# Latent attention with heads in two groups, and another order of work at the end of the first recurrent mixer

**Profiler page.** The page is one execution under the profiler, slowest core; times in us unless marked ns, Lnnn a source line. Parts: engine busy times, 40 slices in busy tenths (PEclk is TensorE's granted clock), DMA queues, the critical chain, the costliest instruction groups (busy, mean ns, idle before and its releaser), DMA issues.

```text
span 1267.9 us, 21520 instructions
## 1 busy us (share of the span) xinstructions
PE 1207.0 (95%) x8116; PEld 1116.1 (88%) x8118; DVE 902.1 (71%) x1716; ACT 677.0 (53%) x1182; POOL 3.5 (0%) x9
## 2 busy tenths in 40 slices
PE   6999969999999888999999999999999999999995
PEld 6999958999998756899999899999899889999984
DVE  7977967878778746688787775665679677556564
ACT  6754535655556644475565554444458555444462
POOL 0000000000000000000000000000000000000000
PEclk9999979999999978999999999999999999999998
DMA  8544222654555412255445465445454145554440
GB/s 353 202 150 150 100 83 106 236 188 172 194 197 181 170 50 100 100 195 198 172 180 198 150 249 195 169 181 198 149 200 149 52 175 201 197 192 167 186 150 34
DMA packets 20440, 211.48 MB, mean 167 GB/s; under 512 B 2401, under 2 KB 2401, under 8 KB 3361
## 3 DMA queue, kind: packets, MB, share of 16 engines
q1 hardware_dynamic: 20016, 208.90, 44.5%
q0 software_dynamic: 368, 1.84, 0.4%
HBM read 209.68 MB, written 1.05 MB: 166 GB/s over the span
## 4 chain that ended last, share of the span: by engine, by line
PE 89%; DVE 6%; ACT 4%; issue 1%; DMA 1%; ACTq 0%; SPq 0%; DVEq 0%
PE ps L330 27%; PE ps L331 26%; PE ps L332 26%; PE ps L335 9%; DVE w_lo L1342 1%; ACT arena L876 1%; ACT arena L926 1%; ACT w_hi L876 1%; DMA vec<-in_vectors 1%; DVE h_lo L1418 0%; PE ps L699 0%; DVE x L1412 0%; ACT h_hi L876 0%; DVE arena L1453 0%; PE ps L536 0%
## 5 line engine op out<-in xcount | busy, mean ns | idle before, releaser
L1342 DVE TENSOR_TENSOR w_lo<-raw,w_hi 128x1024 fp32r<-128x1024 f32 (+1 forms) x390 | 448.9, 1167 | 75.4 <-ACT w_hi L876 74.9
L330 PE MATMUL ps<-h_hi,w_hi 128*128 128x256 f32 x1608 | 455.9, 284 | 3.5 <-DVE h_lo L1418 3.5
L332 PE MATMUL ps<-h_hi,w_lo 128*128 128x256 f32 x1608 | 455.0, 283 | 0.0
L331 PE MATMUL ps<-h_lo,w_hi 128*128 128x256 f32 x1608 | 454.9, 283 | 0.0
L876 ACT ACTIVATE w_hi<-raw 128x1024 fp32r<-128x1024 f32 (+1 forms) x390 | 383.5, 1009 | 39.2 <-PE ps L332 37.9
L330 PEld LDWEIGHTS ps<-h_hi,w_hi 128*128 128x128 f32 x1608 | 308.2, 192 | 7.6 <-issue 4.5
L331 PEld LDWEIGHTS ps<-h_lo,w_hi 128*128 128x128 f32 x1608 | 308.3, 192 | 3.0
L332 PEld LDWEIGHTS ps<-h_hi,w_lo 128*128 128x128 f32 x1608 | 308.2, 192 | 0.0
L330 PE MATMUL ps<-w_hi,y_hi 128*128 128x512 f32 (+2 forms) x550 | 213.9, 389 | 6.8 <-DVE y_lo L1685 3.8
L331 PE MATMUL ps<-w_lo,y_hi 128*128 128x512 f32 (+2 forms) x550 | 211.1, 384 | 0.0
L332 PE MATMUL ps<-w_hi,y_lo 128*128 128x512 f32 (+2 forms) x550 | 210.0, 382 | 0.0
(11 more groups left out here) (272 smaller groups left out, 981.6 us busy)
## 6 DMA issues: line engine op xcount, KB each, us to landing
raw<-in_stream SPq DMA_DIRECT2D x130, 1536.0 KB, 6.5
x<-in_x SPq DMA_DIRECT2D x1, 1024.0 KB, 4.9
arena<-in_mem SPq DMA_DIRECT2D x1, 1024.0 KB, 11.9
x<-in_x POOLq DMA_DIRECT2D x1, 1024.0 KB, 5.8
out<-arena SPq DMA_DIRECT2D x4, 256.0 KB, 2.5
vec<-in_vectors SPq DMA_DIRECT2D x1, 893.0 KB, 6.6
arena<-in_final POOLq DMA_DIRECT2D x1, 512.0 KB, 3.8
arena<-in_masks SPq DMA_DIRECT2D x1, 352.0 KB, 12.0
```

The costliest lines, as they stand in the source:

```text
L330: pe.matmul(o, lh, rh, start=start, stop=False, skip_group_check=True)
L331: pe.matmul(o, lh, rl, start=False, stop=False, skip_group_check=True)
L332: return pe.matmul(o, ll, rh, start=False, stop=stop, skip_group_check=True)
L1342: dve.tensor_tensor(w_lo[:, s, a], raw[:, s, a], w_hi[:, s, a], ALU.subtract).then_inc(s_lo, 1)
```

**Timings so far.**

| what | value |
|---|---|
| median of three runs | 1269.7 us |
| the profiled execution, its own time | 1269.67 us |
| its span in the trace | 1267.9 us |
| TensorE busy | 1207.0 us (95%) |
| VectorE busy | 902.1 us (71%) |
| ScalarE busy | 677.0 us (53%) |
| DMA, mean over the span | 167 GB/s |
| chain that ended last | TensorE 89%, VectorE 6%, ScalarE 4% |
| TensorE busy from 160 to 170 us, clock granted | 3.62 of 10 us, 0.82 |
| TensorE busy from 170 to 180 us, clock granted | 7.20 of 10 us, 0.50 |
| TensorE busy from 440 to 450 us, clock granted | 6.71 of 10 us, 0.83 |

**Task.**

```python
# layer 0: z = h @ hg_w_in; per head of 6 (width 128), o is the gated linear recurrence over q, k, v
o = rms_norm(o, onorm_g) * jax.nn.silu(gate)

# layer 1: z = h @ mla_w_in, split into cq (384), ckv (256), kpe (64) and the memory's queries (256)
q  = (rms_norm(cq, qa_g) @ w_uq).reshape(B, S, 6, 192)
kv = (rms_norm(ckv, kva_g) @ w_ukv).reshape(B, S, 6, 256)
k_nope, v = kv[..., :128], kv[..., 128:]
k = rms_norm(concatenate([k_nope, broadcast(kpe)], -1), kn_g)
q = rms_norm(q, qn_g)
q, k = rope on the last 64 columns of each
y = causal softmax attention(q, k, v)

# both layers
m = memory_attention(z[..., -256:], rms_norm(mem, mem_norm_g), w_mem_kv, mem_q_norm_g, mem_k_norm_g)
x = x + concatenate([y, m], -1) @ w_out
x = x + conv_ffn(rms_norm(x, ffn_norm_g), ...)
```

**Change tried.** At the end of the recurrent mixer the gate's two units are cut into halves, three of which are multiplied beside levels 4, 5 and 6 and the last behind the recurrence's output. ScalarE squares that output in PSUM with a sum per head (`accum_out`); VectorE gates it from PSUM to SBUF in two halves of three heads. The scores of the attention to the memory move from ahead of the output projection to behind its first row, and the keys of the second memory (`mem_keys(1)`) to its seventh row; the projection begins with its first head ready, not with all six.

In the latent mixer `cq` and `ckv` are transposed as they are, between the input products; their factors are applied by ScalarE when it takes the products with `U_UQ` and `U_UKV` from PSUM. The heads' statistics and rotation are made in two groups (queries 0 to 3 with keys 0 and 1, then the rest); the gains of the rotated columns are multiplied into the rotation table once. The keys and values of heads 4 and 5, the memory's queries and a weight unit's split move on ScalarE behind the first two key diagonals. Twelve matmuls without use (`warm(12)`) ahead of the loop are left out, and `head_S` issues the three matmuls over 128 rows before the three over 64.

```diff
             def beside_memory(l):
                 def ready(k):
-                    if l == 1 and k == 1:
-                        pe.wait_ge(sem("y_ready"), KT + HEADS)
-                        ma_scores(1)
-                    if k == 3 + l:
+                    if k == 1:
+                        pe.wait_ge(sem("y_ready"), KT * l + HEADS)
+                        ma_scores(l)
+                    if k == 4:
                         ma_transposes(l)
                     if k == 5:
                         ma_output(l)
-                    pe.wait_ge(sem("y_ready"), KT * l + (max(k + 1, HEADS) if l == 0 else k + 1))
+                    if l == 0 and k == 6:
+                        mem_keys(1)
+                    pe.wait_ge(sem("y_ready"), KT * l + k + 1)
...
             for l in range(LEVELS):
                 level(l)
-                if l >= len(HG_UNITS):
+                if l in (4, 5):
+                    if l == 4:
+                        pe.wait_ge(s_evac, EV[HG_UNITS[2]])
+                    m = rows(U_G, 0, 384, (4, 5), h_hi, h_lo, part=(4 * (l - 4), 4 * (l - 3)))
+                    if l == 5:
+                        m.then_inc(s_used, 1)
+                elif l == 6:
+                    pe.wait_ge(s_evac, EV[HG_UNITS[3]])
+                    rows(U_G + 1, 0, 384, (6, 7), h_hi, h_lo, part=(0, 4))
+                if l >= 4:
                     continue
...
-            m.then_inc(sem("hg_o_ready"), 1)
-            pe.wait_ge(s_evac, EV[U_G + 1])
-            mem_keys(1)
+                m.then_inc(sem("hg_o_ready"), 1)
+            rows(U_G + 1, 0, 384, (6, 7), h_hi, h_lo, part=(4, KT)).then_inc(s_used, 1)
+            pe.wait_ge(s_evac, EV[U_G])
             ma_queries(0)
-            pe.wait_ge(sem("mkT_done"), 2)
-            ma_scores(0)
-            pe.wait_ge(sem("ho_done"), T)
             for h in range(HEADS):
+                if h == 2:
+                    pe.wait_ge(s_evac, EV[U_G + 1])
+                if h % 3 == 0:
+                    pe.wait_ge(sem("ho_done"), h // 3 + 1)
                 for t in range(T):
-                    m = pe.transpose(ps[:, h // 2, (h % 2) * S + t * P:(h % 2) * S + (t + 1) * P],
+                    m = pe.transpose(ps[:, YT_BANK[h // 2], (h % 2) * S + t * P:(h % 2) * S + (t + 1) * P],
                                      ho[:, t, h * P:(h + 1) * P], ident)
                 if h % 2:
...
+            def c_transposes(i0, i1):
+                for i in range(i0, i1):
+                    src = cq[:, :, i * P:(i + 1) * P] if i < 3 else ckv[:, :, (i - 3) * P:(i - 2) * P]
+                    b, col = ((6, 0), (6, S), (7, 0), (1, 0), (1, S))[i]
+                    for t in range(T):
+                        m = pe.transpose(ps[:, b, col + t * P:col + (t + 1) * P], src[:, t, :], ident)
+                    if i in (1, 2, 4):
+                        m.then_inc(sem("cT_ready"), 1)
             rows(U_MLA, 0, 384, (1, 2), h_hi, h_lo, norm=2).then_inc(s_used, 1)
             rows(U_MLA + 1, 0, 320, (3, 4), h_hi, h_lo).then_inc(s_used, 1)
+            pe.wait_ge(s_evac, EV[U_MLA])
+            c_transposes(0, 3)
             rows(U_MLA + 2, 0, MEM_W, (5, 0), h_hi, h_lo).then_inc(s_used, 1)
-            pe.wait_ge(sem("c_done"), 1)
-            for i in range(5):
-                src = cq[:, :, i * P:(i + 1) * P] if i < 3 else ckv[:, :, (i - 3) * P:(i - 2) * P]
-                b = (6, 6, 7, 7, 1)[i]
-                for t in range(T):
-                    m = pe.transpose(ps[:, b, (i % 2) * S + t * P:(i % 2) * S + (t + 1) * P], src[:, t, :], ident)
-                if i % 2 or i == 4:
-                    m.then_inc(sem("cT_ready"), 1)
+            pe.wait_ge(s_evac, EV[U_MLA + 1])
+            c_transposes(3, 5)
+            ckv_hi, ckv_lo = y_hi[:, 3:5, :], y_lo[:, 3:5, :]
+            pe.wait_ge(sem("cT_done"), 2)
+            rows(U_UQ, 0, 384, (2, 3), y_hi, y_lo, 3, 768).then_inc(sem("uq_ready"), 1)
+            rows(U_UQ, 384, 384, (4, 6), y_hi, y_lo, 3, 768).then_inc(s_used, 1)
             pe.wait_ge(sem("cT_done"), 3)
+            rows(U_UKV, 0, 512, (7, 1), ckv_hi, ckv_lo, 2, 1536).then_inc(sem("ukv_ready"), 1)
             pe.wait_ge(s_evac, EV[U_MLA + 2])
...
-            rows(U_UQ, 0, 384, (1, 2), y_hi, y_lo, 3, 768).then_inc(sem("uq_ready"), 1)
-            rows(U_UQ, 384, 384, (3, 4), y_hi, y_lo, 3, 768).then_inc(s_used, 1)
-            rows(U_UQ + 1, 0, 384, (5, 6), y_hi, y_lo, 3, 384).then_inc(s_used, 1)
-            for j, b in enumerate(((7, 0), (1, 2), (3, 4))):
-                if j:
-                    pe.wait_ge(s_evac, EV[U_UQ])
-                m = rows(U_UKV, 512 * j, 512, b, y_hi[:, 3:5, :], y_lo[:, 3:5, :], 2, 1536)
-                m.then_inc(sem("ukv_ready") if j < 2 else s_used, 1)
-            pe.wait_ge(s_evac, EV[U_UKV])
+            rows(U_UQ + 1, 0, 384, (5, 0), y_hi, y_lo, 3, 384).then_inc(s_used, 1)
+            pe.wait_ge(s_evac, EV[U_UQ])
+            rows(U_UKV, 512, 512, (2, 3), ckv_hi, ckv_lo, 2, 1536).then_inc(sem("ukv_ready"), 1)
+            pe.wait_ge(sem("k_sums"), 1)
+            rows(U_UKV, 1024, 512, (7, 1), ckv_hi, ckv_lo, 2, 1536).then_inc(s_used, 1)
             ma_queries(1)
-            pe.wait_ge(sem("q_done"), 1)
-            pe.wait_ge(sem("ma_qT_done"), 2)
-            warm(12)
+            pe.wait_ge(s_evac, EV[U_UQ + 1])
+            pe.wait_ge(sem("group_done"), 1)
...
                     pe.wait_ge(sem("mla_sm_done"), h - 1)
-                for n, (t, s_) in enumerate(((0, 0), (1, 1), (1, 0))):
-                    o = ps[:, h % 2, n * P:(n + 1) * P]
-                    tt, ss = slice(t * P, t * P + P), slice(s_ * P, s_ * P + P)
-                    full(o, r[:, 0, tt], r[:, 2, ss], True, False)
-                    m = full(o, r[0:ROPE, 1, tt], r[0:ROPE, 3, ss], False, True)
+                if h == 1:
+                    pe.wait_ge(s_evac, EV[U_UKV])
+                for part, (w, a, b) in enumerate(((P, 0, 2), (ROPE, 1, 3))):
+                    for n, (t, s_) in enumerate(((0, 0), (1, 1), (1, 0))):
+                        tt, ss = slice(t * P, t * P + P), slice(s_ * P, s_ * P + P)
+                        m = full(ps[:, h % 2, n * P:(n + 1) * P], r[0:w, a, tt], r[0:w, b, ss],
+                                 part == n == 0, part == 1)
...
-            for n in range(2):
-                u = U_G + n
-                act.wait_ge(s_used, u + 1)
+            def gate(n):
+                act.wait_ge(s_used, U_G + n + 1)
                 for t in range(T):
                     m = act.activation(hg[:, t, n * 384:(n + 1) * 384], ps[:, 4 + 2 * n + t, 0:384], ACT.Silu)
                 evac.inc(m)
+            gate(0)
+            for t in range(T):
+                act.wait_ge(sem("hg_o_ready"), t + 1)
+                for h in range(HEADS):
+                    i = 174 + t * HEADS + h
+                    m = act.activation(hsq[:, i - 174, :], ps[:, 2 * t + h // 4, (h % 4) * P:(h % 4 + 1) * P], ACT.Square,
+                                       accum_out=small[:, i:i + 1])
+            m.then_inc(sem("ho_squares"), 1)
+            gate(1)
+            ma_queries(0)
             split(U_OUT0 + 2)
-            act.wait_ge(sem("hg_o_ready"), 1)
-            for t in range(T):
-                copy(ho[:, t, 0:512], ps[:, 2 * t, :])
-                copy(ho[:, t, 512:HW], ps[:, 2 * t + 1, 0:256]).then_inc(sem("ho_copied"), 1)
-            mem_kT(1)
-            ma_queries(0)
             for h in range(HEADS):
                 act.wait_ge(sem("yT_ready"), h // 2 + 1)
...
-            unit(U_MLA + 1, *normed(ckv, (3, 4), 320))
-            unit(U_MLA + 2, *normed(qm1, (5, 0), MEM_W))
...
-            split(U_UQ + 2)
...
-            split(U_UKV + 2)
-            for j, banks in enumerate(((7, 0), (1, 2), (3, 4))):
...
+            split(U_UQ)
...
+            evac_only(U_MLA + 1, *normed(ckv, (3, 4), 320))
+            c_high(0, 3)
+            split(U_UQ + 1)
+            c_high(3, 5)
+            split(U_UKV)
+            evac_only(U_MLA + 2, *normed(qm1, (5, 0), MEM_W))
...
+            def queries(banks, a):
+                return [lambda t=t: copy(q[:, t, a:a + 384], ps[:, banks[t], 0:384], C_FACTOR[:, t:t + 1])
+                        for t in range(T)]
...
+            def keys_values(j, banks):
                 for t in range(T):
-                    m = copy(kv[:, t, 512 * j:512 * j + 512], ps[:, banks[t], :])
-                if j == 0:
-                    m.then_inc(sem("kv_copied"), 1)
+                    copy(kv[:, t, 512 * j:512 * j + 512], ps[:, banks[t], :], C_FACTOR[:, 2 + t:3 + t])
                 for t in range(T):
                     for h in range(2 * j, 2 * j + 2):
-                        i = t * HEADS + h
-                        m = act.activation(ksq[i], ps[:, banks[t], (h % 2) * 256:(h % 2) * 256 + P],
-                                           ACT.Square, scale=QK ** -0.5, accum_out=small[:, 12 + i:13 + i])
-            evac.inc(m)
-            ma_queries(1)
```

(198 more changed lines are left out.)

45 lines of the change are left out of this document (4 added, 41 removed).

**Outcome.** Change in run time: -1.5%.

| | before | after |
|---|---|---|
| median, first comparison | 1270.18 us | 1248.85 us |
| median, measured again on another chip | 1269.43 us | 1248.68 us |
| span of the profiled execution | 1267.9 us | 1247.8 us |
| mean clock granted in it | 0.978 | 0.984 |
| TensorE, VectorE, ScalarE busy | 1207.0, 902.1, 677.0 us | 1193.5, 896.5, 680.3 us |

The ratio is 0.9845 (95% interval 0.9824 to 0.9866), and 0.984 (0.9818 to 0.9863) the second time: about 21 us less. Equal points of the two chains of waits show where the 20.1 us between the spans lie. Each difference is that of two stretches between the same two points.

The account below looks back on a forecast made before the run. TensorE was taken to set the end nearly everywhere, so only places where it waits could pay: 1269.7 - 9 (recurrent mixer) - 5 (latent mixer) is about 1256 us, range 1246 to 1265 with 8 chances in 10.

Parts of the forecast that it names:

- 9 us from the recurrent mixer: Tail of the recurrent mixer: output projection starts about 12 us earlier, about 3 us come back, a gain of 9 us.
- 5 from the latent one: Start of the latent attention's loop: first head's copies at about 446 us instead of 451.67, a gain of 5 to 6 us.
- the loop itself stays bound by TensorE and ScalarE in turn: Latent attention's loop over heads: it stays bound by the two engines in turn; no gain was counted for it.
- A start of the output projection about 12 us earlier: Recurrent mixer's tail: without copies and head sums, and after half the gating, the first output matmul starts about 12 us before 174.08.
- about 3 us were to come back: Recurrent mixer's output projection: scores and second keys now sit inside it and return about 3 us of the earlier start.
- ScalarE's queue: Ahead of the latent loop: ScalarE's copies, squares and splits stay as many, one split of 2.84 us still ahead; gain 5 to 6 us.
- the removed wait of 2.4 us: Before the latent loop: transposing before normalizing removes this TensorE wait, mostly contained in the 5 to 6 us gain.
- Twelve matmuls without use, 4.23 us: Ahead of the latent loop: the twelve idle matmuls go, 4.23 us, but the loop's start needs ScalarE.
- The other side: Latent loop longer at half clock, started no earlier by ScalarE, and recurrence stretched by VectorE's two splits: about 1271 us; slower 0.04.

**Why the prediction held in part.**

The time was forecast at 1256 us and measured at 1248.85. The direction and the two places were right; the sum, 9 us from the recurrent mixer and 5 from the latent one, was short by 7 us. One step of it failed, the loop over heads, which brought about 10 us and was put at nothing. The 5 us came as forecast; whether the 9 us were too much, the runs leave open.

**The step that failed: "the loop itself stays bound by TensorE and ScalarE in turn."** It does, and no gain was counted for it; but TensorE's part of a turn became shorter. The forecast looked only at places where TensorE waits, and here its own work shrank. That is the main cause of the measured outcome. The change issues a head's three score matmuls over 128 rows and then the three over 64, instead of alternating. With this order alone the kernel before falls from 1269.43 to 1259.39 us (0.992 of it, 0.990 to 0.994), about half of the whole gain; with the old order put back the changed kernel rises from 0.9845 to 0.9939 of the kernel before. At full clock a head's scores take 1.80 instead of 2.57 us, and in the kernel before all six heads' scores stand on the chain that ends last (in the changed kernel the first five). At full clock a weight load follows the one ahead of it by 0.11 us where the row count stays and by 0.31 us where it changes, so that a change costs 0.20 us, and there are four fewer per head. This holds from 128 to 64 rows, into the same place in PSUM, as from 64 to 128, into another.

The Trainium skill (TensorEngine Tiling (Array Packing), Tiling Modes, Key Properties) says that a change of tiling mode, unlike a mere change of tile, drains TensorE. The trace agrees in that each change of the row count delays the next load by 0.20 us; that these matmuls run in different tiling modes, no row of it names.

The trace of before had the hint: twelve score passes in 2.57 us, 0.21 us each, beside the eight of the keys, all over 128 rows, in 1.04 us, 0.13 each. The forecast read the turn's length and did not ask why passes of the same width took longer.

**Why the order is worth 10 us and not 4.6.** Six heads at 0.77 us make 4.6 us. The rest goes with less time at half clock (1.2 GHz). With the order alone the mean granted clock rises from 0.978 to 0.982, which over these spans is about 56 and 45 us at half clock; 10 us less of it would be worth up to 5 us, an estimate. In its traced execution the kernel before ran two turns of the loop at half clock, the one with the order alone a part of one; that is 4.3 of the 8.2 us by which its stretch from the first to the last head's scores is shorter. In the kernel before the clock fell near 460 us, after ten microseconds in which TensorE was busy for 7.1; in the changed kernel the loop starts at half clock, after TensorE has idled for 6.2 us. A turn at half clock takes 8.80 us in the old order and 7.63 in the new one, not 5.64 and 4.87. That the new order leaves the half clock sooner is not shown: of the executions whose loop starts there, those with the new order ran one turn and a part of the next (the changed kernel, twice), two, three, or three and a part, and the one with the old order three and a part. The executions of one kernel differ too, 1246.58 us at 0.988 and 1251.95 us at 0.981 in the changed kernel. The Trainium skill (TensorE: Matmul & The Clock Gate, Part 1: The HAM clock gate) calls the ramp of the clock variable from run to run, with which these agree.

**The recurrent mixer: the start right, the way back open.** A start of the output projection about 12 us earlier was forecast, and 12.5 us were measured (174.08 to 161.59), 5.6 of them by the end of the recurrence. Of them about 3 us were to come back; in the pair of executions set side by side it was 5.7, so that 9 us became 6.8. The kernel with the latent part alone (1255.02 us) puts it at 6.2 us, with an interval that holds 9. Executions differ by as much: VectorE's last work ahead of the latent mixer begins at 387.31 to 389.91 us in four with the new recurrent part and at 396.59 to 398.46 in three with the old, 8.4 us between the means. In both traces of the changed kernel most of the projection's first row ran at half clock (0.43 instead of 0.23 us a matmul), which took 1.5 us; in the others it did not. What had been forecast as returning, the scores and keys between the projection's rows, is there. What was missed is ScalarE's order: the copy of the second memory's keys stands ahead of the next unit's splits and waits for TensorE's seventh row, VectorE idles 3.7 us for the splits, the residual follows late, and TensorE, having waited 3.4 us for it, runs its next matmuls at half clock. With the copy behind the split the stretch to the residual is 2.35 us shorter; the whole kernel's time (0.9841 of the kernel before, against 0.9845) does not show it.

**The latent mixer up to its loop: right.** ScalarE's queue was said to bind, with 5 to 6 us to win, the removed wait of 2.4 us contained in them; measured are 5.8 us from the first input row to the first head's copies, and the same within 0.1 us in every traced execution (55.1 us with the old latent part, 49.2 to 49.3 with the new, from VectorE's last work ahead of it). Twelve matmuls without use, 4.23 us, were listed among what goes, and were rightly not added: put back into idle time in the changed kernel they cost nothing (1248.93 us).

**The other side.** The forecast named a way to a longer time: more half clock without the twelve matmuls, and a recurrence stretched by two weight splits at once. Neither came. The mean granted clock is 0.985 with the twelve and without; the output of the recurrence begins at 147.44 instead of 153.06 us.

The parts sum to the whole within the noise: 10.0 us (order alone) and 6.2 us (recurrent part) leave 4.5 us of the 20.7 on the last chip for the rest of the latent part, where the trace shows 5.8.

**What to carry to other kernels.**

When passes of the same width take different times in one trace, look at what stands between them: here an order of matmuls that groups equal row counts cost nothing and was worth about as much as all the rest of a rearranged pipeline. On an engine that works in order, work that is needed late but waits for another engine belongs behind the work that the next stage needs. And where TensorE idles and its clock falls, cost a saving on the chain at both levels of the clock.

**What was not expected of the hardware.**

A change between matmuls over 128 and over 64 rows cost about 0.20 us at 2.4 GHz. At 1.2 GHz the twelve passes took 4.41 us in the alternating order and 3.23 us in the grouped one, from which the same reckoning gives about 0.30 us a change, an estimate. A change of the column count costs as much in the float32 products: from the keys' passes with 128 columns to those with 64 the loads stand 0.31 us apart (461.32 and 461.63 us in the changed kernel). Between the transposes of the same two widths ahead of them it is 0.11 us (460.66 and 460.77); why was not tried. And with an order that shortens only these matmuls the mean granted clock over whole executions was 0.982, not 0.978, though single ones overlap (0.979 to 0.985 and 0.973 to 0.984).
